# Reordering the work of ScalarE and VectorE at the start of a seven-product SwiGLU, and SiLU ahead of one weight split

**Profiler page.** The page is one execution under the profiler, slowest core; times in us unless marked ns, Lnnn a source line. Parts: engine busy times, 40 slices in busy tenths (PEclk is TensorE's granted clock), DMA queues, the critical chain, the costliest instruction groups (busy, mean ns, idle before and its releaser), DMA issues. The chain is left out here.

```text
span 1450.9 us, 29059 instructions
## 1 busy us (share of the span) xinstructions
PE 1435.5 (99%) x10925; PEld 1382.9 (95%) x10925; DVE 999.3 (69%) x1955; ACT 632.4 (44%) x1104; POOL 40.6 (3%) x77
## 2 busy tenths in 40 slices
PE   8999999999999999999999999999999999999998
PEld 7998889999999999999999988899999999999998
DVE  6438755779998349995442677557899953799732
ACT  5223444656555125553232244456475531355421
POOL 0101100000000000000010011000000000000000
PEclk9999999999999999999999999999999999999999
DMA  4523321232433223323252243113243332433332
GB/s 143 160 73 113 103 59 48 89 102 59 114 90 89 81 78 109 96 78 100 69 146 86 61 124 92 45 52 111 61 112 92 87 101 60 110 94 87 94 93 69
DMA packets 225471, 131.51 MB, mean 91 GB/s; under 512 B 4568, under 2 KB 220560, under 8 KB 225376
## 3 DMA queue, kind: packets, MB, share of 16 engines
q1 hardware_dynamic: 220624, 114.11, 27.9%
q0 software_dynamic: 4656, 16.10, 3.6%
q10 hardware_dynamic: 96, 0.02, 0.0%
HBM read 122.04 MB, written 8.18 MB: 90 GB/s over the span
## 5 line engine op out<-in xcount | busy, mean ns | idle before, releaser
L1681 PE MATMUL ps<-act,hi_down 128*128 128x288 f32 x1408 | 245.0, 296 | 0.0
L1681 PE MATMUL ps<-mix,hi_of 128*128 128x288 f32 x1280 | 224.7, 298 | 2.3 <-DVE mix L1229 1.3
L1818 PE MATMUL ps<-mix,hi_of 128*128 128x288 f32 x1024 | 211.7, 301 | 0.0
L1681 PEld LDWEIGHTS ps<-act,hi_down 128*128 128x128 f32 x1408 | 207.2, 189 | 0.0
L1681 PEld LDWEIGHTS ps<-mix,hi_of 128*128 128x128 f32 x1280 | 187.8, 189 | 5.4 <-DVE mix L1229 1.7
L1818 PEld LDWEIGHTS ps<-mix,hi_of 128*128 128x128 f32 x1024 | 162.5, 188 | 11.9 <-issue 8.0
L867 ACT ACTIVATE hi_S<-sum_S 128x512 fp32r<-128x512 f32 x176 | 110.1, 631 | 108.7 <-PE ps L2081 82.5
L1818 PE MATMUL ps<-mix,lo_of 128*128 128x288 f32 x512 | 150.8, 295 | 0.0
L1681 PE MATMUL ps<-act,lo_down 128*128 128x288 f32 x704 | 150.8, 296 | 0.0
L2081 PE MATMUL ps<-sums_b,hi_S 128*128 128x288 f32 x704 | 142.6, 295 | 0.6 <-DVE p_f L1505 0.6
L2081 PE MATMUL ps<-sums_a,hi_A 128*128 128x288 f32 x704 | 142.7, 295 | 0.1
(11 more groups left out here) (247 smaller groups left out, 2663.8 us busy)
## 6 DMA issues: line engine op xcount, KB each, us to landing
raw_of<-in_w_in SPq DMA_DIRECT2D x56, 512.0 KB, 3.7
raw_down<-in_w_down SPq DMA_DIRECT2D x32, 704.0 KB, 4.6
pair_raw<-in_w_gate SPq DMA_DIRECT2D x42, 512.0 KB, 3.9
pair_raw<-in_w_up SPq DMA_DIRECT2D x42, 512.0 KB, 5.1
raw_of<-in_w_out SPq DMA_DIRECT2D x16, 512.0 KB, 4.1
strip_even<-bias_lines POOLq DMA_DIRECT2D x8, 320.0 KB, 5.0
strip_odd<-bias_lines POOLq DMA_DIRECT2D x8, 320.0 KB, 5.5
stage<-in_x_prompt SPq DMA_DIRECT2D x4, 512.0 KB, 4.7
```

Of the source, the lines that this page charges most:

```text
L1681: last = nc.tensor.matmul(ps[:, bank + half, 0:HALF], weights(w, slot, nk)[:, k, :], src[:, k, part, HALF * half:HALF * half + HALF], star ...
L1818: last = nc.tensor.matmul(ps[:, half_bank(i), 0:HALF], weights(w, n % 2, KD)[:, k, :], mix[:, k, part, HALF * half:HALF * half + HALF], st ...
```

**Timings so far.**

| | before |
|---|---|
| time, median of 3 runs | 1450.45 us (1450.27 to 1452.63) |
| time of the profiled execution / its span | 1452.63 us / 1450.9 us |
| TensorE matmuls busy | 1435.5 us (99%) |
| VectorE busy | 999.3 us (69%) |
| ScalarE busy | 632.4 us (44%) |
| TensorE clock granted, mean | 0.999 of full speed |
| HBM read / written | 122.04 MB / 8.18 MB |

**Computes.**

```python
def merge_and_ffn(x, o_a, o_r, g_r, ret_norm, w_out, g_ffn, w_gate, w_up, w_down):
    ...
    x = x + jnp.concatenate([o_a, o_r], axis=-1) @ w_out
    h = rms_norm(x, g_ffn)
    return x + (jax.nn.silu(h @ w_gate) * (h @ w_up)) @ w_down
```

**Change tried.** Three things are put in another order; no work is added or removed. (1) At the last block of W_out, ScalarE scales the last block of x into h_f (operand_last) ahead of the conversion of three blocks of sums_b (sum_hi). (2) For the first pair of each group, VectorE does corner_12 and corner_22 one step earlier, behind lo_A22 and the sums S1 and S2; in group 0, ScalarE's copy of the RMS factor (rms_rows) comes ahead of hi_S2 and not behind it. (3) In every later pair but the last, ScalarE does the SiLU of the pair before ahead of hi_A11 of the next pair and not behind it.

```diff
                     if c == U_OUT - 1:
+                        operand_last()
                         eng.wait_ge(w_used, U_LAYER * l + FIRST_DOWN + RING)
                         sum_hi(0, slice(0, KH - 1), 2 * KH - 2)
-                        operand_last()
                     operand_hi(c)
...
                         if name == "A22":
                             corner_11(first)
-                        if name == "S2" and g == 0:
-                            rms_rows(l)
+                            if g == 0:
+                                rms_rows(l)
 
                     def steps(n):
                         product_1(n)
+                        silu(n.prev())
                         follow(n, "A11")
-                        silu(n.prev())
                         follow(n, "A22")
...
                     follow(first, "A11")
+                    follow(first, "A22")
                     weight_sum(g, first.next(), "S1")
-                    follow(first, "A22")
+                    corner_12(first)
                     weight_sum(g, first.next(), "S2")
-                    corner_12(first)
+                    corner_22(first)
                     follow(first, "S2")
                     weight_sum(g, first.next(), "S3")
-                    corner_22(first)
                     follow(first, "S1")
```

**Effect.**

| | before | after |
|---|---|---|
| time, median | 1450.61 us (1450.27 to 1452.63) | 1462.03 us (1461.37 to 1462.35) |
| span of the profiled execution | 1450.9 us | 1459.9 us |
| TensorE waits at its products (L2081), sum of the list | 3.2 us | 10.3 us |

A forecast was written before the change was run, and what follows sets the result against it. TensorE, busy 1435.5 of 1450.9 us, sets the end, movable only by its waits at the start of group 0 of each FFN; 2 x (1.6 + 1.0 + 0.6) = 6.4 us slower, rounded down: 1456.3 us, range 1453.0 to 1459.5.

The forecast's parts named there:

- the mechanism of the SiLU: Later pairs: lo_A11 starts 0.78 us later, VectorE's cycle goes from 10.45 to 11.23 us, about nine pairs lose 0.12 us each.
- the delayed conversion: Last block of W_out: conversion of sums_b ends near 344.15, VectorE's subtraction starts 1.5 us later, product A12 1.1 us later.
- what the early corner_22 removes in group 0: First pair: A22's 1.29 us wait can go, but comes back at S3 of the next pair, VectorE's work being the same.
- the term of group 1: Group 1 of each layer: later pairs lose about 0.6 us, after 1.3 us of slack is spent first.
- the rounding down of the sum: Whole kernel: 6.4 us rounded down a little, since the last term hangs on a difference of two nearly equal cycles.
- the slack: Group 1: 1.3 us to spend before the later pairs' loss counts.
- The term of group 0: Group 0 of each layer: +1.6 us for S3 from all parts, then 1.0 us from about nine pairs losing 0.12 us.

**Why the prediction went the right way and fell short by half of the loss.**

**The main cause.** The change makes the kernel 11.4 us slower (1450.61 to 1462.03 us) because it makes VectorE wait where it had not waited, and VectorE has next to no time to spare there: in the 11.11 us that TensorE needs for a pair (one step of the loop, seven products), VectorE has 10.45 us of work, 94%. With the SiLU ahead of the weight split hi_A11 on ScalarE, VectorE stands still for 0.67 us in every pair until hi_A11 is there. This part alone took 1457.3 us, 6.3 us more than before, and is the largest of the three. With the same SiLU order and VectorE given the next weight sum to do during the stall, the kernel took 1451.9 us and the loss was almost gone; so the stall is the cause, and not ScalarE's order as such. The two other parts cost 2 us each by the traces, also through waits of VectorE: 1453.0 us with the last operand scaled ahead of the conversion that VectorE needs, and 1453.8 us with the two sums corner_12 and corner_22 of the first pair done one step earlier (the early corners).

**Right: the direction and the mechanism of the SiLU.** The prediction said that VectorE's cycle of 10.45 us would become 11.23 us, just over TensorE's 11.11, so that about 0.12 us would be lost in every pair, beside a first delay. The cycle is 11.21 to 11.22 us, and where the clock stayed at full speed the drift is 0.11 us per pair. The page of the profile would have said the opposite, since VectorE is busy for only 69% of the span: that share is an average over the whole run, and in these stretches a stall of two thirds of a microsecond was enough.

**Right: the delayed conversion.** The prediction said that scaling the last operand first can't start earlier, as it needs VectorE's addition, and that the conversion it overtakes would make VectorE start 1.5 us later and TensorE's product A12 1.1 us later. Alone this measured a VectorE wait of 1.67 us in place of 0.20, a TensorE wait of 1.12 us, and 1.0 us per layer at the end. The Trainium skill, "PSUM — Partial Sum Buffer", section "Engine vs sequencer instructions", states that the queues of ScalarE and VectorE are strict FIFO. The trace agrees: ScalarE stood idle for 3.79 us before the scaling, and in the last 0.80 us of it the conversion queued behind could have run, as in the kernel before it starts together with that addition of VectorE.

**Right: what the early corner_22 removes in group 0 comes back.** TensorE's wait of 1.29 us at the product A22 of the first pair disappeared in both layers, and with this part alone the product S3 of the second pair waited 1.84 us where it had waited 0.28. The net was 0.0 us in each group 0: VectorE's work up to made_16, the sum that S3 waits for, was the same, only its order differed.

**Wrong: the term of group 1.** The prediction set out from the reading that only waits at the start of group 0 (the first 11 pairs of a layer) can move the time, and gave 0.6 us to each group 1 (the other 11 pairs), for the SiLU alone. The changed kernel lost 2.7 us in each, 4.2 us more in the two together than the sum held, and that is most of its error of 5.7 us. Another 0.5 us is the rounding down of the sum from 6.4 us. Two readings failed in the step: of the 2.1 us that a group 1 lost beyond the forecast, 0.8 us go to the first (with the SiLU order alone a group 1 lost 1.40 us) and 1.3 us to the second.

The first is the slack. The prediction said that group 1 has 1.3 us of slack to spend before VectorE's delay reaches TensorE. The rows of the kernel before, group 1 of layer 0, timeline (L1512 is corner_12, L1519 corner_22, L1505 made_16 of the second pair, and the last row its product S3):

```profile
546.80 0.46 DVE L1512 TENSOR_TENSOR work<-ps,p_f 128x288 f32<-128x288 f32 x1 [0.31 <-PE ps L2081]
548.40 0.45 DVE L1519 TENSOR_TENSOR work<-ps,p_f 128x288 f32<-128x288 f32 x1
...
555.22 0.45 DVE L1505 TENSOR_TENSOR p_f<-ps,p_f 128x288 f32<-128x288 f32 x1
...
556.12 0.42 PE L2081 MATMUL ps<-sums_b,hi_S 128*128 128x288 f32 x2
```

made_16 ends at 555.67 and S3 starts at 556.12: 0.45 us between them. In the rows of the changed kernel below, where S3 does wait for made_16, it starts 0.15 us behind its end (558.72 to 558.87), so the slack was 0.30 us. The figure of 1.3 us comes out if S3's start is reckoned as four products behind ScalarE's copy of the pair's first result, which starts well behind the product it reads. That it was reckoned so is inferred, as the prediction does not show its working. The row of S3 itself was there to be read.

The second is that the early corners were costed in group 0 alone. In group 0 VectorE is behind, and the products S4 and S3 that the two corners read have long ended. The last matmul of S3 and the start of corner_22 in the kernel before, group 0 of layer 0:

```profile
352.52 0.29 PE L2081 MATMUL ps<-sums_b,lo_S 128*128 128x288 f32 x1
...
355.97 0.45 DVE L1519 TENSOR_TENSOR work<-ps,p_f 128x288 f32<-128x288 f32 x1
```

In group 1 VectorE is on time, so the same order asks for the products too early. The changed kernel, group 1 of layer 0:

```profile
547.89 0.46 DVE L1512 TENSOR_TENSOR work<-ps,p_f 128x288 f32<-128x288 f32 x1 [0.91 <-PE ps L2081]
549.48 0.46 DVE L1519 TENSOR_TENSOR work<-ps,p_f 128x288 f32<-128x288 f32 x1 [0.53 <-PE ps L2081]
...
558.27 0.45 DVE L1505 TENSOR_TENSOR p_f<-ps,p_f 128x288 f32<-128x288 f32 x1
...
558.87 0.50 PE L2081 MATMUL ps<-sums_b,hi_S 128*128 128x288 f32 x2 [1.50 <-DVE p_f L1505]
```

VectorE idles 1.44 us for TensorE where it idled 0.31. made_16 comes 3.05 us later by the clock of the trace, and since the first copy of group 1 came 1.09 us later, 2.0 us of that are new: 1.2 of the corners and 0.8 of the SiLU. Less 0.3 us of slack the delay of S3 is 1.7 us, and nine pairs of drift add 1.0 us: 2.7 us. The costs do not add up like terms, as the slack is spent once: alone, the corners cost 1.05 and the SiLU 1.40 us in group 1, together 2.70.

**Group 0: the right size, in part by luck, and the clock, which was not foreseen.** The term of group 0 was 2.6 us, 1.6 to the product S3 of the second pair and 1.0 of drift. In layer 1, where the clock stayed at full speed, it measured 2.63 us, but S3 came 1.8 us later and the pairs behind it lost 0.8 us: two misses of 0.2 us that cancel. Layer 0 lost 3.28 us. S3 came 1.8 us later there too, and the granted clock was 0.50 for about 3 us behind the 2.60 us in which TensorE waited for made_16; the 0.65 us between the layers goes with it. The Trainium skill, "TensorE: Matmul & The Clock Gate", section "Part 1: The HAM clock gate", says that the clock has the two levels 1.2 and 2.4 GHz and that activity releases the lower one. The trace agrees with the two levels; a wait of almost the same length, 2.55 us, left the clock at full speed in layer 1.

**What stays open.** The separate parts add to 9.9 us in the traces and the change has 11.3. The slack spent once accounts for 0.5 us (group 1), the clock goes with 0.65 us, and the last 0.2 us are not explained. With the SiLU order undone, the timed runs were 6.3 us over the kernel before and the trace only 4.1; two of the four runs, at a lower mean clock, took 2 us more, and there is no trace of those. The early corners alone took 2.7 us by the median of the runs and 2.0 us in the trace, which is of the fastest of them.

**What to carry to other kernels.**

Where two engines hand work to each other once per step, compare the length of their cycles in that stretch, not their shares of the span: VectorE at 69% of the span was within 0.66 us of TensorE's cycle, so any wait longer than that, met in every step, becomes time. Before an instruction is moved forward in an in-order queue, look up when its input is ready, in every place where the same code runs; if it is not ready, everything behind it waits too, and a wait that cannot be avoided is filled with an instruction that is ready. Read the slack from the rows of the producer's end and the consumer's start themselves, and take off the time that lies between the two where the consumer does wait (0.15 us here).

**What the runs showed that was not expected.**

TensorE's granted clock fell to its lower level behind waits of 2.60 us (the change, layer 0) and 2.01 us (the change with the stall filled, layer 1), and stayed at full speed behind 2.55 us and 2.07 us in the other layer of the same two kernels; no run here tells what decides. How much a fall costs depends on what holds TensorE next. With VectorE's stall filled the fall cost 1.4 us (2.66 against 1.28 us). In the changed kernel it cost 0.65 us (3.28 against 2.63 us), since VectorE, whose cycle was longer than TensorE's, would have held TensorE up in the pairs behind it anyway: after the fall eight pairs in layer 0 took 88.85 us, TensorE's pace of before (88.86 us), where the same pairs of layer 1 took 89.72 us.
